# Six unread fp32 products between the third norm's transposes and the first attention projection

### What does this kernel compute?

```python
def second_block(x, c, ...):
    ...
    h = _modulate(_rmsnorm(x, g_mix[layer]), shift_mix, scale_mix)
    qkv = h @ w_in[layer]
    q_d, k_d, v_d, q_s, k_s, v_s = jnp.split(qkv, ...)
    o_dil = _dilated_mixture(heads_d(q_d), heads_d(k_d), heads_d(v_d)).reshape(b, s, D_DIL)
    o_sb = _stick_breaking_attention(heads_s(q_s), heads_s(k_s), heads_s(v_s)).reshape(b, s, D_SB)
    mixed = jnp.concatenate([_rmsnorm(o_dil, g_dil_out[layer]),
                             _rmsnorm(o_sb, g_sb_out[layer])], axis=-1)
    x = x + gate_mix[:, None, :] * (mixed @ w_out[layer])
    h2 = _modulate(_rmsnorm(x, g_ffn[layer]), shift_ffn, scale_ffn).reshape(b * s, d)
    y = _hierarchical_moe(h2, ...).reshape(b, s, d)
    x = x + gate_ffn[:, None, :] * y
```

### What does the change do?

Behind the two calls of `turn_normed`, with the norm's four banks still held, TensorE takes a bank, claims it, and multiplies the identity with the first 256 columns of the first token tile six times, in fp32. Nobody reads that bank's contents, and no semaphore is raised. Besides, eight semaphores go: their signals are raised on other semaphores (`stat_ok`, `tab_ok`, `mc_mm`, `rt_mm`, `rk_mm`), and the waits' counts are adapted.

```diff
             held.update(nb3)
             turn_normed(nb3, 0)
             turn_normed(nb3, 1)
+            b = bank("busy")
+            claim(b)
+            for _ in range(6):
+                e.matmul(ps[b][:, 0:256], ident, X[:, 0, 0:256], start=True, stop=True)
             held.clear()
             bb = nb3
             turn_at[0] = bb[0]
...
-            e.matmul(ps[b][:, 0:36], ones, CWS, start=True, stop=True).then_inc(w.up(cb_mm), 1)
+            e.matmul(ps[b][:, 0:36], ones, CWS, start=True, stop=True).then_inc(w.up(mc_mm), 1)
...
-            mm.then_inc(w.up(ss_mm), 1)
+            mm.then_inc(w.up(rt_mm), 1)
...
-            w.wait_ge(vs_ok, 1)
+            w.wait_ge(stat_ok, 1)
...
-                    w.wait_ge(sq_ok, 1)
+                    w.wait_ge(stat_ok, 2)
```

More of the change, by code:

```diff
@@ L441, in program @@
         (n_mm, tile0_mm, wsum_mm, mix_mm, merge_mm, inner_mm, mean_mm, pool_mm, wide_mm, xt_mm, mc_mm, mr_mm, sb_mm,
-         sbs_mm, sv_mm, di_mm, dt_mm, dv_mm, os_mm, xo_mm, cb_mm, ss_mm, rt_mm, hn_mm, rk_mm, ov_mm, xg_mm, gu_mm,
+         sbs_mm, sv_mm, di_mm, dt_mm, dv_mm, os_mm, xo_mm, rt_mm, hn_mm, rk_mm, xg_mm, gu_mm,
          turn_mm, down_mm, y0_mm, y_mm) = (
@@ L445, in program @@
             "n_mm tile0_mm wsum_mm mix_mm merge_mm inner_mm mean_mm pool_mm wide_mm xt_mm mc_mm mr_mm sb_mm sbs_mm sv_mm "
-            "di_mm dt_mm dv_mm os_mm xo_mm cb_mm ss_mm rt_mm hn_mm rk_mm ov_mm xg_mm gu_mm turn_mm down_mm y0_mm y_mm "
+            "di_mm dt_mm dv_mm os_mm xo_mm rt_mm hn_mm rk_mm xg_mm gu_mm turn_mm down_mm y0_mm y_mm "
             ).split())
-        (warm_ok, nsq_ok, dg_ok, v_ok, sig_ok, vs_ok, u_ok, z_ok, g_ok, sq_ok, crs_ok, silu_ok, vnorm_ok, ple_ok, post_ok,
-         cond_ok, ffa_ok, pg_ok, hfa_ok, qkv_ok, mr_ok, sbe_ok, die_ok, osq_ok, hs_ok,
-         rs_ok, hn_ok, ex_ok, xga_ok, hsa_ok, fin_ok) = (
+        (warm_ok, nsq_ok, dg_ok, v_ok, sig_ok, stat_ok, u_ok, z_ok, g_ok, silu_ok, vnorm_ok, ple_ok, post_ok,
+         ffa_ok, pg_ok, hfa_ok, qkv_ok, mr_ok, sbe_ok, die_ok, osq_ok, hs_ok,
+         rs_ok, hn_ok, xga_ok, hsa_ok, fin_ok) = (
             sem(n) for n in (
-            "warm_ok nsq_ok dg_ok v_ok sig_ok vs_ok u_ok z_ok g_ok sq_ok crs_ok silu_ok vnorm_ok ple_ok post_ok cond_ok "
-            "ffa_ok pg_ok hfa_ok qkv_ok mr_ok sbe_ok die_ok osq_ok hs_ok rs_ok hn_ok ex_ok xga_ok "
+            "warm_ok nsq_ok dg_ok v_ok sig_ok stat_ok u_ok z_ok g_ok silu_ok vnorm_ok ple_ok post_ok "
+            "ffa_ok pg_ok hfa_ok qkv_ok mr_ok sbe_ok die_ok osq_ok hs_ok rs_ok hn_ok xga_ok "
             "hsa_ok fin_ok "
             ).split())
-        (blank_ok, rv_ok, vst_ok, vn_ok, glu_ok, tap_ok, cs_ok, wst_ok, tab_ok, mix_ok, pools_ok, cc_ok, cn_ok,
+        (blank_ok, rv_ok, vst_ok, vn_ok, glu_ok, tap_ok, cs_ok, tab_ok, mix_ok, pools_ok, cc_ok, cn_ok,
          bra_ok, brc_ok, brb_ok, az_ok, ada_ok, ffm_ok, mc_ok, pg2_ok, hf_ok, sbm_ok, sbw_ok, dim_ok, lt_ok,
@@ L462, in program @@
             sem(n) for n in (
-            "blank_ok rv_ok vst_ok vn_ok glu_ok tap_ok cs_ok wst_ok tab_ok mix_ok pools_ok cc_ok cn_ok bra_ok "
+            "blank_ok rv_ok vst_ok vn_ok glu_ok tap_ok cs_ok tab_ok mix_ok pools_ok cc_ok cn_ok bra_ok "
             "brc_ok brb_ok az_ok ada_ok ffm_ok mc_ok pg2_ok hf_ok sbm_ok sbw_ok dim_ok lt_ok od_ok ors_ok xo_ok "
@@ L672, in wst_sums @@
             def wst_sums():
-                w.wait_ge(wst_ok, 1)
+                w.wait_ge(tab_ok, 1)
                 for i in range(2):
@@ L679, in wst_sums @@
                         .then_inc(w.up(wsum_mm), 1)
-                    free[b] = [(tab_ok, 4 * i + 4)]
+                    free[b] = [(tab_ok, 4 * i + 5)]
             def mix(i):
@@ L1265, in tensor @@
                     w.wait_ge(wl_ok, 2)
-                    e.matmul(ps[b][:, 0:1], ones, over, start=True, stop=True).then_inc(w.up(ov_mm), 1)
+                    e.matmul(ps[b][:, 0:1], ones, over, start=True, stop=True).then_inc(w.up(rk_mm), 1)
                     free[b] = [(wl_ok, 3)]
@@ L1409, in scalar @@
             w.wait_ge(vst_ok, 6)
-            e.activation(rs, rs, ACTF.Sqrt, bias=c_("eps")).then_inc(w.up(vs_ok), 1)
+            e.activation(rs, rs, ACTF.Sqrt, bias=c_("eps")).then_inc(w.up(stat_ok), 1)
             w.wait_ge(d_cst, 16)
@@ L1446, in scalar @@
                     w.wait_ge(mix_ok, 12)
-                    e.activation(SQ, CVO, ACTF.Square).then_inc(w.up(sq_ok), 1)
+                    e.activation(SQ, CVO, ACTF.Square).then_inc(w.up(stat_ok), 1)
                 for tt in range(2):
@@ L1454, in scalar @@
             e.activation(ps[bank_of["var"]][:, 256:512], ps[bank_of["var"]][:, 0:256], ACTF.Sqrt, bias=c_("eps"))\
-                .then_inc(w.up(crs_ok), 1)
+                .then_inc(w.up(stat_ok), 1)
             def silu(c0):
@@ L1468, in scalar @@
                     silu(4 * n - 6)
-            e.activation(cond, COL[:, row_at["c_2"][0]:row_at["c_2"][0] + 8], ACTF.Silu).then_inc(w.up(cond_ok), 1)
+            e.activation(cond, COL[:, row_at["c_2"][0]:row_at["c_2"][0] + 8], ACTF.Silu).then_inc(w.up(stat_ok), 1)
             take(first["pool"])
@@ L1794, in scalar @@
                 e.activation(SQ2[k % 2] if k else SQA, XTN[:, k, :], ACTF.Square).then_inc(w.up(hs_ok), 1)
-            w.wait_ge(ss_mm, 1)
+            w.wait_ge(rt_mm, 2)
             e.activation(rsx, ps[bank_of["ss"]][:, 0:2], ACTF.Sqrt, bias=c_("eps"), scale=1.0 / D)                .then_inc(w.up(rs_ok), 1)
@@ L1804, in scalar @@
             w.wait_ge(route_ok, 15)
-            e.activation(EX, EX, ACTF.Exp).then_inc(w.up(ex_ok), 1)
+            e.activation(EX, EX, ACTF.Exp).then_inc(w.up(stat_ok), 1)
             warm(ACTF.Silu)
@@ L1946, in vector @@
             e.tensor_tensor(WST.rearrange("p (h i) -> p h i", h=8), WS.rearrange("p (h i) -> p h i", h=8),
-                            c_("sgum").unsqueeze(1).broadcast_to((128, 8, 128)), ALU.mult).then_inc(w.up(wst_ok), 1)
+                            c_("sgum").unsqueeze(1).broadcast_to((128, 8, 128)), ALU.mult).then_inc(w.up(tab_ok), 1)
             conv(14)
@@ L2034, in vector @@
             RS = ps[bank_of["var"]][:, 256:512]
-            w.wait_ge(crs_ok, 1)
+            w.wait_ge(stat_ok, 3)
             invert(RS, cn_ok)
@@ L2068, in ada @@
                 w.wait_ge(raw_sem[u.slot], u.landed)
-                w.wait_ge(cond_ok, 1)
+                w.wait_ge(stat_ok, 4)
                 row, acc = ADA[:, 512 * j:512 * j + 512], ps[bank_of[name]][:, :]
@@ L2342, in vector @@
             sb_low(0)
-            w.wait_ge(cb_mm, 1)
+            w.wait_ge(mc_mm, 2)
             own()
@@ L2434, in weights @@
             def weights():
-                w.wait_ge(ex_ok, 1)
+                w.wait_ge(stat_ok, 5)
                 own()
@@ L2540, in vector @@
                         .then_inc(w.up(wl_ok), 1)
-                    w.wait_ge(ov_mm, 1)
+                    w.wait_ge(rk_mm, 2)
                     own()
```

### What did one profiled run look like?

One profiled execution on the slowest core, in us unless ns is written; L12 is line 12 of the kernel. 1 busy time (PEld: TensorE's weight loads), 2 busy tenths in 40 slices (PEclk: granted clock), 3 DMA queues, 4 the chain that ended last, 5 costly groups with the idle time before them and its releaser, 6 DMA issues.

```text
span 1089.9 us, 16602 instructions
## 1 busy us (share of the span) xinstructions
PE 996.9 (91%) x6894; PEld 736.4 (68%) x6894; DVE 528.6 (48%) x980; ACT 391.9 (36%) x559; POOL 498.4 (46%) x210
## 2 busy tenths in 40 slices
PE   7999999999999999999899999999959687859777
PEld 6989988788788888888798895544425243424333
DVE  1998896655367776214358554333213122212114
ACT  7345455554474544446597441000000000000003
POOL 5987699879498887888666510000000000000000
PEclk9999999999999999999999999999989898989889
DMA  9745455546469999638443889999999999999996
GB/s 380 281 166 185 148 201 192 173 190 267 173 232 396 362 362 373 263 116 325 144 155 116 351 347 416 429 425 428 425 429 425 434 427 424 431 426 426 431 422 255
DMA packets 36655, 341.96 MB, mean 314 GB/s; under 512 B 4065, under 2 KB 4449, under 8 KB 6114
## 3 DMA queue, kind: packets, MB, share of 16 engines
q1 hardware_dynamic: 35280, 337.82, 77.6%
q10 hardware_dynamic: 1298, 3.05, 0.7%
HBM read 339.81 MB, written 1.05 MB: 313 GB/s over the span
## 4 chain that ended last, share of the span: by engine, by line
PE 65%; DMA 25%; DVE 6%; ACT 3%; issue 1%; POOL 0%; DVEq 0%; SPq 0%; ACTq 0%
DMA body<-in_gu 21%; PE ps L552 15%; PE ps L554 15%; PE ps L553 15%; PE ps L1201 6%; PE ps L1243 4%; DMA body<-in_dn 4%; PE ps L1232 2%; PE ps L1182 1%; PE ps L734 1%; ACT sph L1334 1%; DVE ar L2314 1%; DVE ar L2308 1%; PE ps L1220 1%; PE ps L787 0%
## 5 line engine op out<-in xcount | busy, mean ns | idle before, releaser
L2607 POOL TENSOR_TENSOR spl<-raw,sph 128x1024 fp32r<-128x1024 f32 x204 | 496.4, 2466 | 139.5 <-ACT sph L1334 139.3
L1334 ACT ACTIVATE sph<-raw 128x1024 fp32r<-128x1024 f32 x204 | 208.3, 1055 | 109.1 <-PE ps L554 91.1
L2615 POOL TENSOR_SCALAR body<-body,SM 128x512 f32<-128x512 f32 x1 | 1.6, 1567 | 447.9 <-DVE SM L1874 447.9
L1826 ACT ACTIVATE ar<-ps 64x256 f32<-64x256 f32 x32 | 12.1, 377 | 332.9 <-PE ps L1201 332.9
L552 PE MATMUL ps<-sph,xbh 128*128 128x512 f32 x304 | 119.6, 394 | 0.4 <-DVE ar L2281 0.4
L554 PE MATMUL ps<-sph,xbl 128*128 128x512 f32 x304 | 118.5, 390 | 0.0
L553 PE MATMUL ps<-spl,xbh 128*128 128x512 f32 x304 | 118.4, 389 | 0.0
L1243 PE MATMUL ps<-ar,ar 128*128 128x512 f32 x240 | 111.6, 608 | 0.0
L552 PE MATMUL ps<-xah,sph 128*128 128x256 f32 x320 | 92.1, 288 | 0.4
L1919 DVE SCALAR_TENSOR_TENSOR ps<-ar,COL,ps 128x256 f32<-128x256 f32 x232 | 92.1, 482 | 0.0
L553 PE MATMUL ps<-xal,sph 128*128 128x256 f32 x320 | 90.5, 283 | 0.0
(11 more groups left out here) (343 smaller groups left out, 1753.6 us busy)
## 6 DMA issues: line engine op xcount, KB each, us to landing
raw<-in_stream SPq DMA_DIRECT2D x127, 1024.0 KB, 5.7
body<-in_gu SPq DMA_DIRECT2D x11, 4096.0 KB, 47.3
body<-in_dn SPq DMA_DIRECT2D x15, 2048.0 KB, 45.7
body<-in_gu SPq DMA_DIRECT2D x10, 2048.0 KB, 25.5
body<-in_gu SPq DMA_DIRECT2D x14, 1024.0 KB, 10.6
body<-in_dn SPq DMA_DIRECT2D x12, 1024.0 KB, 11.9
tops<-in_gu SPq DMA_DIRECT2D x6, 2048.0 KB, 39.9
tops<-in_dn SPq DMA_DIRECT2D x4, 2048.0 KB, 47.8
```

The source lines that it names most:

```text
L1334: e.activation(u.half(SPH[u.n % NSP], h), u.half(RAW[u.slot], h), ACTF.Copy).then_inc(w.up(hi_ok), 1)
L1826: e.activation(HS[x % 2][0:64, :], ps[bank_of["gu", x]][0:64, 0:256], ACTF.Silu).then_inc(w.up(hsa_ok), 1)
L2607: e.tensor_tensor(u.half(SPLO[u.n % NSP], h), u.half(RAW[u.slot], h), u.half(SPH[u.n % NSP], h), ALU.subtract).then_inc(w.up(lo_ok), 1)
```

### What were the times without the change?

| what | before |
|---|---|
| median of three runs | 1093.29 us |
| span of the profiled execution | 1089.9 us |
| TensorE matmul busy | 996.9 us (91%) |
| VectorE, ScalarE, GpSimd busy | 528.6, 391.9, 498.4 us |
| chain that ended last, by engine | TensorE 65%, DMA 25%, VectorE 6%, ScalarE 3% |
| HBM read | 339.81 MB, 313 GB/s over the span |

### What happened to the run time?

New time over old: 1.009, so slower.

The kernel became slower: 1102.15 us in the median of four runs (1100.31 to 1103.14), against 1093.07 us for the kernel before in four runs beside them (1090.07 to 1094.33). The ratio is 1.009, with a 95% interval of 1.0077 to 1.0103.

What follows compares the result with a forecast made beforehand. The prediction took a chain through TensorE to bound the kernel where the change acts: the projection starts 8.0 us late after the bank wait and cold products, less 1.1 us of clock, 6.9 us late; 1100.1 us, range 1097.0 to 1102.5.

Steps and rivals of the forecast that it cites:

- Which bank, and until when: Before the first attention projection: the claimed bank is that of VectorE's fourth old-token copy, so TensorE sits until 530.6 us.
- The price of a product: Six products before the first projection: about 0.45 us each at half clock, some 2.6 us together, ending at 533.2 us.
- The clock's return: In the first projection: the clock rises about 3.3 us after TensorE's restart, less runs cold, giving back 1.1 us.
- Nothing behind swallows it: From the projections to the end: softmax and expert loads wait on them, DMA is full from 640 us; 6.9 us stay.
- The other side: At the gap before the projection: bank free in time, products keep the clock up, about 1.5 us faster, 1091.8 us.
- The semaphores: The merged semaphores keep the same order and should cost nothing.

Runs made afterwards that it cites:

- the wait alone: Kernel after with the six products left out, the bank still claimed and the semaphores merged: 1097.42 us, ratio 1.0055 to the kernel before.
- its twin without products: Kernel after with the fourth old-token transpose moved behind the norm's transposes and the six products left out, semaphores merged: 1091.61 us, ratio 0.9998.

### Why was the prediction right in its cause and short in its size?

The main cause of the measured 9.1 us (1102.15 against 1093.07) is the claim of a PSUM bank that VectorE was still to read, with the six products serialised behind it. With the claim kept and the products left out the kernel took 1097.42 us, 5.28 more than the kernel before beside it (1092.14). With all six products in a bank that was free it took 1092.63 us, 0.07% more, with an interval that holds no difference. With the merged semaphores alone it took 1091.79 us. The step of the prediction that failed is the price of the six products, put at 2.6 us and measured at 4.52. The time still lies within the stated range of 1097.0 to 1102.5 us, but only 0.35 us from its end.

**Which bank, and until when: right.** The prediction found by the rotation that the claimed bank was that of the fourth copy of the old tokens, and that TensorE would sit until 530.6 us. The products started at 530.41 us after 7.72 us of idling, released by that copy. The wait was put at 5.4 us (530.6 against the projection's old start at 525.18); with the wait alone the first scores came 5.33 us later than in the kernel before, counted from the first transpose of the old tokens (33.34 against 28.01).

**The price of a product: wrong, the mis-sized term.** The prediction read "Eight products of 512 columns take 3.63 us at full clock" and so gave the six, of 256 columns, some 2.6 us at half clock. But those were eight records, and an fp32 product leaves two: the code at that line, L1243 of the kernel before, makes four products where the chain counts eight. So one of 512 columns took 0.91 us (3.63 / 4), twice what was read. In the same way the six products of the change stand in the trace as twelve records. They held the projection up for 4.52 us (530.41 to 534.93), 0.75 us each. A line of the same shape would have given the price: the pooling step makes 16 fp32 products of 256 columns, and the chain of the kernel after shows them so, with the same 6.91 us as in the kernel before:

```profile
223.77 6.91 PE ps L734 x32
```

That is 0.43 us each (6.91 / 16) at the upper clock, and twice that, 0.86 us, is an estimate for the lower one; the measured 0.75 lies between, since the clock rose before the last products had ended (one record of the twelve took 0.795 us at most and 0.379 at least). A matmul in fp32r, the format of the split halves, of as many columns stands 0.12 us from the next at the upper clock, so full fp32 costs 3.6 times as much; at 512 columns it is four times (0.91 against 0.23, the spacing of the fp32r matmuls ahead of the transposes). The Trainium skill, in "FP8 and Floating Point Precision", section "TensorE Precision Notes", says that true FP32 makes four passes through the array. The traces come near it, with 3.6 and 4.0, if an fp32r matmul is one pass, which no run here shows by itself.

**The clock's return: right in kind, somewhat larger.** The prediction took 1.1 us off again, because the products would use up most of the stretch that TensorE runs at the lower clock after its wait. They used up all of it: from the second one on the projection's matmuls stood 0.12 us apart, where those of the kernel before had stood 0.21 us apart for the first 3.3 us. The start came 10.0 us later (19.01 against 9.01 behind the first transpose) and the first scores 8.6 (36.64 against 28.01), so 1.4 us came back. The sum with the measured terms: 5.5 of waiting (the projection started 14.49 us behind the first transpose with the wait alone, 9.01 before) and 4.5 of products, less 1.4, is 8.6 us, where the prediction had 5.4 and 2.6, less 1.1, and 6.9 (on top of 1093.29 that makes 1100.2 us; its forecast says 1100.1).

**Nothing behind swallows it: right.** The prediction expected the delay to reach the end, by way of the expert loads. The first expert load behind the dense weights was issued 8.64 us later (97.37 against 88.73, from the first transpose), 5.34 us later with the wait alone. The delay of the first scores went through the attention unchanged to the tenth of a microsecond, and from 654 us on the DMA engines were full (1.02). The last half microsecond to a microsecond between that and the time arose behind it, where the profiles of all these kernels scatter about as much (484.9 to 486.2 us from that load's issue to the end of the span); it was not traced to a cause.

**The other side: did not happen, and is smaller than it was thought.** The prediction's best case was a bank that is free in time, which keeps the clock up and ends at 1091.8 us. With such a bank the clock was up from the projection's start, but the products ran for 3.69 us and ended at 526.1 us, where the first operand, the low half of the normed tokens, had been ready at about 524.8 us. The first scores came at 27.92 us instead of 28.01, and the time was 1092.63 us against 1092.14. Products that were as cheap as the prediction had them (2.6 us at half clock) would by that sum have fitted into the gap of 3 us; these did not. The cause in this case is thus both the bank and the price, and the bank is the larger.

**The semaphores: right.** They were said to cost nothing, and the kernel with them alone took 1091.79 us, with a ratio of 1.0002 and an interval that holds no difference.

### What carries over to other kernels?

Work that nobody reads still needs a place to write to. Where all eight PSUM banks have readers, a filler waits for the reader of the bank that it is given, here the last of four copies, and the work behind it on the same engine waits too: look first at which bank the rotation gives, and when its last reader ends. None of the four banks with the old tokens would have done here, since even the first of these copies ended only at 527.98 us (527.28 + 0.70), behind the gap; what freed a bank was to move one of these transposes behind the products. Price a filler from a row with the same type and shape, and hold the row's count against the code, since records are not products. And compare it with the gap: 2.6 us of products (6 times 0.43) in a gap of 3 us fit only if the clock is up while they run.

### What was not expected of the hardware?

The clock falls at other places from one trace to the next where TensorE's work up to there is the same. The 16 transposes of the normed tokens took 1.97 us in the kernel before and in that with the wait alone, 2.80 us in the kernel after, and 2.99 us with the merged semaphores alone. (They took 2.75 us with the products in the free bank and 3.40 us in its twin without products, but there the moved transpose leaves 2.50 us of idling ahead of them instead of 1.03.) With the merged semaphores alone the windows show:

```profile
520.00:525.00 5.00, 2.99 (x16) 2.59 (x16) 3.52 (x7) 4.38 (x8) 2.35 (x1) 0.58 0.15 44
525.00:530.00 5.00, 4.92 (x23) 4.95 (x24) 4.26 (x7) 3.41 (x5) 2.43 (x2) 0.50 0.60 210
530.00:535.00 5.00, 5.00 (x40) 5.00 (x40) 0.59 (x1) 1.28 (x2) 2.30 (x1) 0.90 0.31 93
```

The windows of the kernel before show for the first of these stretches:

```profile
520.00:525.00 5.00, 1.97 (x16) 1.73 (x16) 3.96 (x8) 4.58 (x9) 2.35 (x1) 1.00 0.14 49
```

The granted clock is 0.58 and 0.50 from 520 to 530 us with the merged semaphores alone; it was 1.00 and 0.66 in the kernel before. The first scores came 1.13 us later (29.14 against 28.01 us behind the first transpose of the old tokens), though the two kernels' times agree over many runs. So a single trace's clock in such a sparse stretch is one draw, worth about a microsecond here. The Trainium skill, in "TensorE: Matmul & The Clock Gate", part 1, says that the number of cold matmuls at a kernel's start varies from run to run of the same kernel. These traces show the like in the middle of a kernel: the cold stretch of the projection lasted about 3.3 us in the kernel before and about 6 us with the merged semaphores alone.
